# Moving the attention's branch products of the first half ahead of the gMLP's spatial products

### What does this kernel compute?

```python
def gmlp_branch(p, g_v, w_s, b_s):
    B, L, _ = p.shape
    u, v = jnp.split(jax.nn.gelu(p), 2, axis=-1)
    v = rms_norm(v, g_v).reshape(B, L // GM_CHUNK, GM_CHUNK, GM_GROUPS, GM_GROUP_W)
    s = jnp.einsum('gij,bnjgc->bnigc', w_s, v) + jnp.swapaxes(b_s, 0, 1)[:, :, None]
    return u * s.reshape(B, L, GM_WIDTH)

def merge_branches(a, b, m, p_gate, w_pa, w_pb, w_pc, w_out):
    ga, gb, gm = jnp.split(jax.nn.sigmoid(p_gate), N_BRANCH, axis=-1)
    y = ga * (a @ w_pa) + gb * (b @ w_pb) + gm * (m @ w_pc)
    return y @ w_out
```

### What does the change do?

The four attention products of the first half leave the loop of 12. Two of them run behind the last `y_back` (Hyena's way back) and ahead of the turns of gMLP, and the other two between the turns and the spatial products. They use PSUM banks 6 and 7, ScalarE evacuates them to a buffer `br_a` of their own (`arena` 52 to 60 KB), in both halves of the merge, and the loop of the first half has the eight products of Hyena and gMLP left. The wait for `b_done` and `m_done` ahead of the loop stays. Its chunk numbers fall by four, so the banks of what follows stay the same.

```diff
@@ -190,6 +190,11 @@
 
         br, sig = f32v(16, 40, n=3, m=4), f32v(40, 44, n=2)
         ylo4, yhi4 = pair(44, 4), pair(0, 4)
+        br_a = f32v(52, 60, n=4)
+
+        def branch_of(b, j):
+            return br_a[:, j] if b == 0 else br[:, b, j]
+
 
         lgT = kb(44, 46)
         sorted_y = kb(0, 41).rearrange("p (k t) -> p k t", k=KD)
@@ -805,6 +810,19 @@
                 gv_sums()
                 y_back(n // 256 - 1)
 
+                def early_branch(j):
+
+                    slot = unit(8)
+                    if j < 2:
+                        pe.wait_ge(*after("gm_gelu", l, 3))
+                        pe.wait_ge(*after("a_done", l, HEADS // 2 - 1, ng - 1))
+                    else:
+                        pe.wait_ge(*after("early_branch_copied", l, j - 2))
+                    project(ps[6 + j % 2][:, 0:n], slot, 512, j * P, j * P + P, n, nk=4, act=aT).then_inc(*now("early_branch_mm", l, j))
+
+                early_branch(0)
+                early_branch(1)
+
 
                 pe.wait_ge(*after("gv_normed", l))
                 pe.wait_ge(*after("uR_copied", l, n // 256 - 1))
@@ -815,6 +833,8 @@
                     for c in range(2):
                         last = nc.tensor.transpose(ps[bk][:, c * P:c * P + P], vn[:, c, tc * P:tc * P + P], ident[:])
                     last.then_inc(*now("gv_turned", l, tc))
+                early_branch(2)
+                early_branch(3)
                 pe.wait_ge(*(after("const_loaded", 9) if l == 0 else after("spatial_loaded", l, 1)))
                 pe.wait_ge(*after("gm_gelu", l, 3))
                 pe.wait_ge(*after("vR_copied", l, n // P - 1))
@@ -840,6 +860,8 @@
                         pe.wait_ge(*after("vR_copied", l, n // P - 1))
                     for b, (act, nk, base) in enumerate(((aT, 4, 0), (bT, 2, 2048), (mT, 2, 3072))):
                         for j in range(4):
+                            if half == 0 and b == 0:
+                                continue
                             if chunk >= 4:
                                 pe.wait_ge(*after("merge_evac", l, chunk - 4))
                             last = project(ps[chunk % 4][:, 0:n], s, 512, j * P, j * P + P, n, nk=nk, base=base, act=act)
@@ -1275,19 +1297,30 @@
                             f(gsq[:, c, 0:n], gl[:, 2 + c, 0:n], ACT.Square).then_inc(*now("gv_sq", l, c))
                 act.wait_ge(*after("gv_sum", l, 1))
                 rsqrt([(grs[:, 0:n], ps[0][:, 0:n], 1.0 / GM, slice(None), now("gv_rsqrt", l))])
+                def early_branch_copy(j):
+
+                    act.wait_ge(*after("early_branch_mm", l, j))
+                    f(branch_of(0, j)[:, 0:n], ps[6 + j % 2][:, 0:n], ACT.Copy).then_inc(*now("early_branch_copied", l, j))
+
+                early_branch_copy(0)
+                early_branch_copy(1)
                 for tc in range(n // P):
                     act.wait_ge(*after("gv_turned", l, tc))
                     f(vR[:, tc, :], ps[(1, 2)[tc % 2]][:, 0:256], ACT.Copy).then_inc(*now("vR_copied", l, tc))
+                early_branch_copy(2)
+                early_branch_copy(3)
 
 
                 chunk = 0
                 for half in range(2):
                     for b in range(3):
                         for j in range(4):
+                            if half == 0 and b == 0:
+                                continue
                             act.wait_ge(*after("branch_mm", l, half, b, j))
-                            if b == 0 and j == 0:
+                            if b == 1 - half and j == 0:
                                 act.wait_ge(*(after("m_done", l, 1) if half == 0 else after("y_ready", l, 3)))
-                            f(br[:, b, j, 0:n], ps[chunk % 4][:, 0:n], ACT.Copy).then_inc(*now("merge_evac", l, chunk))
+                            f(branch_of(b, j)[:, 0:n], ps[chunk % 4][:, 0:n], ACT.Copy).then_inc(*now("merge_evac", l, chunk))
                             chunk += 1
                     for b in range(3):
                         group = 9 + 4 * half + b
@@ -1787,7 +1820,7 @@
                 chunk = 0
                 for half in range(2):
                     y = ylo4 if half == 0 else yhi4
-                    chunk += 12
+                    chunk += (8, 12)[half]
                     for b in range(3):
                         group = 9 + 4 * half + b
                         for p in range(where(l, group) + 1, where(l, group + 1) + 1 - (half and b == 2)):
@@ -1796,13 +1829,13 @@
                             dve.wait_ge(*after("merge_evac", l, chunk))
                             chunk += 1
                             g = half * 12 + b * 4 + j
-                            tt(br[:, b, j, 0:n], br[:, b, j, 0:n], sig[:, g % 2, 0:n], ALU.mult).then_inc(*now("gated", l, g))
+                            tt(branch_of(b, j)[:, 0:n], branch_of(b, j)[:, 0:n], sig[:, g % 2, 0:n], ALU.mult).then_inc(*now("gated", l, g))
                             if b == 2:
                                 dve.wait_ge(*after("gated", l, g))
-                                link(tt(br[:, 0, j, 0:n], br[:, 0, j, 0:n], br[:, 1, j, 0:n], ALU.add))
-                                link(tt(br[:, 0, j, 0:n], br[:, 0, j, 0:n], br[:, 2, j, 0:n], ALU.add))
-                                link(nc.vector.tensor_copy(y[:, j, 0, 0:n], br[:, 0, j, 0:n]))
-                                tt(y[:, j, 1, 0:n], br[:, 0, j, 0:n], y[:, j, 0, 0:n], ALU.subtract).then_inc(*now("y_ready", l, 4 * half + j))
+                                link(tt(branch_of(0, j)[:, 0:n], branch_of(0, j)[:, 0:n], branch_of(1, j)[:, 0:n], ALU.add))
+                                link(tt(branch_of(0, j)[:, 0:n], branch_of(0, j)[:, 0:n], branch_of(2, j)[:, 0:n], ALU.add))
+                                link(nc.vector.tensor_copy(y[:, j, 0, 0:n], branch_of(0, j)[:, 0:n]))
+                                tt(y[:, j, 1, 0:n], branch_of(0, j)[:, 0:n], y[:, j, 0, 0:n], ALU.subtract).then_inc(*now("y_ready", l, 4 * half + j))
                     for p in range(*((where(l, 12) + 1, where(l, 13) + 1) if half == 0 else (where(l, 16), where(l, 17) + 1))):
                         split_at(l, p)
 
@@ -1819,7 +1852,7 @@
                     dve.wait_ge(*after("out_mm", l, c))
                     for st in range(ns):
                         cs = slice(st * 256, st * 256 + 256)
-                        last = stt(xT[:, c, cs], ps[(48 + c) % 4][:, cs], modc[:, 16 + c, st:st + 1], xT[:, c, cs], ALU.mult, ALU.add)
+                        last = stt(xT[:, c, cs], ps[(44 + c) % 4][:, cs], modc[:, 16 + c, st:st + 1], xT[:, c, cs], ALU.mult, ALU.add)
                         if st < ns - 1:
                             link(last)
                     last.then_inc(*now("x_mixed", l, c))
```

### What does the profiler show before the change?

How to read it: one execution, slowest core, us unless ns; L and a number is a source line. 1 busy time by engine, 2 the same in 40 slices (tenths; PEclk the granted TensorE clock), 3 DMA queues, 4 the chain that set the end, 5 groups by cost and what they waited for, 6 DMA issues and landing times.

```text
span 1786.5 us, 37739 instructions
## 1 busy us (share of the span) xinstructions
PE 1405.3 (79%) x16121; PEld 1043.8 (58%) x16122; DVE 1108.7 (62%) x1340; ACT 983.0 (55%) x1059; POOL 10.0 (1%) x20
## 2 busy tenths in 40 slices
PE   3598899799988679999994845968789856676664
PEld 1345555444443379999994423546678636666663
DVE  3534545346481766888882455455657667899972
ACT  3746543245441647878781256544456356888871
POOL 1000000000000000000000000000000000000000
PEclk9798999999989789999997956979899867988886
DMA  8311204055551107999981433222637514999980
GB/s 303 126 48 41 100 1 142 1 188 190 188 184 54 55 3 288 347 357 345 344 293 48 144 127 116 76 95 81 226 131 278 205 33 156 393 394 395 395 304 25
DMA packets 148590, 322.43 MB, mean 180 GB/s; under 512 B 4730, under 2 KB 16478, under 8 KB 148496
## 3 DMA queue, kind: packets, MB, share of 16 engines
q1 hardware_dynamic: 147296, 317.20, 49.3%
q0 software_dynamic: 1200, 3.87, 0.6%
HBM read 320.00 MB, written 1.05 MB: 180 GB/s over the span
## 4 chain that ended last, share of the span: by engine, by line
PE 56%; DVE 16%; ACT 12%; DMA 10%; issue 4%; DVEq 1%; SPq 0%; ACTq 0%
PE banks L478 55%; DVE wlo L1454 9%; DMA stage<-in_moe_w_up 9%; ACT whi L1055 6%; ACT arena L1055 5%; DVE arena L1454 3%; DMA stage<-in_w_mod 1%; DVE arena L1462 1%; ACT L1055 1%; ACT h L1055 1%; PE banks L1026 1%; DVE xT L1462 0%; DVEq L2018 0%; DVE arena L1458 0%; DVEq L2017 0%
## 5 line engine op out<-in xcount | busy, mean ns | idle before, releaser
L1454 DVE TENSOR_TENSOR wlo<-stage,whi 128x2048 bf16<-128x2048 f32 (+3 forms) x252 | 670.3, 2690 | 220.3 <-ACT whi L1055 220.1
L478 PE MATMUL banks<-arena,whi 128*128 128x144 bf16 (+3 forms) x6656 | 593.5, 227 | 128.6 <-DVE wlo L1454 100.6
L1055 ACT ACTIVATE whi<-stage 128x2048 bf16<-128x2048 f32 (+3 forms) x252 | 553.1, 2224 | 40.2 <-DMA stage<-in_moe_w_gate 18.0
L478 PEld LDWEIGHTS banks<-arena,whi 128*128 128x128 bf16 x6656 | 468.6, 103 | 171.5 <-issue 96.9
L478 PE MATMUL banks<-arena,wlo 128*128 128x144 bf16 (+3 forms) x3328 | 550.5, 227 | 1.5 <-issue 1.5
L1055 ACT ACTIVATE arena<-banks 128x512 f32<-128x512 f32 (+4 forms) x355 | 180.3, 533 | 445.0 <-PE banks L478 391.3
L478 PE MATMUL banks<-arena 128*128 128x128 bf16 (+8 forms) x1544 | 260.0, 330 | 108.4 <-DVE arena L1458 33.1
L478 PEld LDWEIGHTS banks<-arena,wlo 128*128 128x128 bf16 x3328 | 332.3, 103 | 21.0 <-issue 4.5
L478 PE MATMUL banks<-h,whi 128*128 128x512 bf16 (+1 forms) x1248 | 299.9, 334 | 37.7 <-DVE h L1454 35.5
L478 PEld LDWEIGHTS banks<-arena 128*128 128x128 bf16 (+4 forms) x1544 | 167.1, 150 | 185.1 <-issue 69.2
L478 PE MATMUL banks<-h,wlo 128*128 128x512 bf16 (+1 forms) x624 | 208.2, 334 | 0.0
(11 more groups left out here) (146 smaller groups left out, 822.7 us busy)
## 6 DMA issues: line engine op xcount, KB each, us to landing
stage<-in_moe_w_gate SPq DMA_DIRECT2D x64, 1024.0 KB, 9.6
stage<-in_moe_w_up SPq DMA_DIRECT2D x64, 1024.0 KB, 7.9
stage<-in_moe_w_down SPq DMA_DIRECT2D x64, 1024.0 KB, 8.5
stage<-in_w_mod SPq DMA_DIRECT2D x24, 2048.0 KB, 9.0
stage<-in_w_in SPq DMA_DIRECT2D x14, 2048.0 KB, 7.9
stage<-in_w_out SPq DMA_DIRECT2D x4, 2048.0 KB, 8.8
stage<-in_w_in SPq DMA_DIRECT2D x6, 1024.0 KB, 5.5
stage<-in_w_pa SPq DMA_DIRECT2D x4, 1024.0 KB, 5.1
```

The costliest lines, as they stand in the source:

```text
L478: return nc.tensor.matmul(o, a, b, start=start, stop=stop)
L1055: return nc.scalar.activation(o, i, func, **kw)
L1454: return nc.vector.tensor_tensor(o, a, b, op)
```

### How fast was the old version?

| | |
|---|---|
| median of three runs | 1789.85 us |
| the profiled execution, its own time | 1788.29 us |
| span of the profiled execution | 1786.5 us |
| TensorE matmuls busy | 1405.3 us (79%) |
| VectorE busy | 1108.7 us (62%) |
| ScalarE busy | 983.0 us (55%) |
| chain that ended last: PE, DVE, ACT, DMA, issue | 56%, 16%, 12%, 10%, 4% |
| mean granted TensorE clock | 0.889 |

### What was expected?

TensorE was taken to set the end, with VectorE's gMLP tail between spatial products and merge. Sums: 2 us with both tails at half clock, 4 if layer 1 escapes, 7 if both; 4.2 us taken, hence 1785.6 us, range 1782.3 to 1788.6.

### Faster or slower?

The kernel needs nearly the same time, 0.32% less.

| | before | changed |
|---|---|---|
| median of 10 runs each | 1789.81 us | 1784.72 us |
| lowest to highest | 1787.33 to 1794.37 | 1780.93 to 1787.00 |
| the profiled execution: time, span | 1788.29, 1786.5 us | 1780.93, 1779.1 us |
| mean granted TensorE clock of the profile | 0.889 | 0.890 |

The ratio is 0.9968 (95% interval 0.9959 to 0.9978): 5.7 us less by the ratio, 5.1 us by the medians. The profiled execution of the changed kernel is its fastest, 3.8 us under its median, so the difference of the two spans (7.4 us) is larger than what the change brought. What follows compares stretches of the program, in several traces.

The account below looks back on a forecast made before the run.

Parts of the forecast that it names:

- The tail stays empty: TensorE's idle gMLP tail, 4.5 us in layer 0 and 4.8 us in layer 1, is not filled by the change.
- Layer 0 gives nearly nothing: Layer 0's loop starts 3.2 us earlier; if TensorE falls to 1.2 GHz in the tail again, the gain is nearly 0.
- Layer 1 at half clock gives 2.0 us: Layer 1's loop of the merge: a gain of 2.0 us where the half clock comes again, instead of 3.8 us.
- the low case: Both layers' tails bring the half clock again: 2 us gained in all.
- Layer 1 escapes the half clock: Layer 1's loop gains 3.8 us, as TensorE's idle time shrinks to about 3 us and the fall is less sure.
- middle case: Half clock behind layer 0's tail but not layer 1's: 4 us gained in all.
- What follows passes the gain on as it is: Behind the merge, a chain of TensorE, ScalarE and VectorE takes the gain on; no size of its own.
- The strongest way to slower: Moved products at half clock cost up to 10 us in layer 0, 5 us in layer 1; a third of that gives 1793.

### Why was the prediction right in its time, and where a step missed?

The main cause of the measured gain of 5.1 us is the new order in layer 1. The change made in layer 1 alone took 1785.4 us, against 1790.5 us before; made in layer 0 alone, 1789.6 us with a ratio of 1.0000 (0.9988 to 1.0012). How it works is seen for 2.1 to 2.4 us of it. Before the change, VectorE was still at Hyena's last split when TensorE had the gMLP's spatial products done, and took up the bias 2.5 us after they began; the attention products then stood behind the whole gMLP tail. With 5.2 us of them moved ahead of the spatial products, part of that work hides under VectorE's Hyena tail. The other half of the gain is not in this stretch; the traces put it behind these products, and its cause stays open. Below, the stage is the time from the start of the last `y_back` to the end of the first half's branch products.

- **The tail stays empty.** Foretold, and so: TensorE rested 4.49 us ahead of the loop in layer 0, as before (4.51), and 3.17 us in layer 1.
- **Layer 0 gives nearly nothing.** Foretold: spatial products 10 us later, the loop 7.05 us behind them, and a half clock that takes the gain back. Measured: 10.0 us, 7.05 us, and no change of the time clear of noise. With the tails filled by matmuls that compute nothing the order was worth 0.4 us there.
- **Layer 1 at half clock gives 2.0 us.** Foretold as the low case, and it is what the stage shows: 25.55 us with the old order (the kernel with the change in layer 0 alone) and 23.43 us with the new one where the clock fell in both, 2.1 us; 23.06 and 20.66 us with the tails filled, 2.4 us.
- **Layer 1 escapes the half clock.** This step missed. The prediction took a middle case of about 4 us in all, in which layer 1 gives 3.8 us, since TensorE's rest shrinks to 3 us there. The rest did shrink, to 3.17 us, and the clock fell all the same: 27 matmuls at half clock at the head of the loop (5.7 us) instead of 18 (3.6 us), so the stage paid 2.9 us where the middle case had nothing. The slower `y_back` (1.7 us more than in the trace of before) is no part of the change: with the old order it was as slow in three traces of four. The clock fell in that short rest although TensorE had worked without a pause for 12.2 us ahead of it, from 1284.99 to 1297.15 us, the last 8.2 of it at full clock (1.00 granted over 1288.90 to 1297.10 us). The foretold 1785.6 us was met (1784.7) with one term too high in the stage, 3.8 us where it measured 2.1 to 2.4, and one left out behind it; that the two nearly make up for each other is luck.
- **What follows passes the gain on as it is.** The prediction put nothing more behind the branch products. This was too plain. From the end of layer 1's branch products to the end, the same instructions took 475.0 us on the mean of four traces with the old order and 472.4 us with the new. A gain there is likely from the timed runs (5 us where the stage shows 2.1 to 2.4), but four traces a side that spread by 3 us don't settle it, and 1.8 of the 2.6 us arise only in the last 125 us of the kernel.
- **The strongest way to slower**, the clock falling earlier so that the moved products run at half pace, did not come: 53 matmuls in 5.70 us in layer 1 at a granted clock of 1.00.

Keeping TensorE busy in the two tails of the kernel before, with 20 matmuls in each that compute nothing, was worth 5.4 and 5.7 us in two timings. The trace of before gives 5.1 us for its slow matmuls behind the tails (15 at 0.21 us and 18 at 0.107 us too much). The sums are alike, the places are not: in the trace of the filled kernel layer 0's stage gained 2.9 us, layer 1's nothing, and the stretch between them 3.3 us.

Layer 0's old order took 36.4 us from `y_back` to the end of its branch products in one trace and 34.9 us in another. The Trainium skill, "TensorE: Matmul & The Clock Gate", Part 1, says that the monitor behind the clock gate runs freely, without regard to the kernel's start, so that the number of slow matmuls differs by run; these traces agree, for behind the same old order and the same tail 15 matmuls ran at half clock in the first of these traces and 9 in the second.

### What carries over to other kernels?

Moving work ahead of a tail does not fill it: ask, for each idle stretch, which waits stand ahead of the work that could run in it, and put the work between the product that feeds the tail and the wait for its result. With the same four products behind the spatial products, where VectorE works at the tail, the kernel took 1771.6 us, 13 us less than with them ahead. And a pair of traces is one draw of the clock each: here the pair put the gain in layer 0, and the two kernels with one layer changed put it in layer 1.

### What did the runs show of the hardware?

The kernel before has TensorE at rest for 4.5 us in layer 0 and 4.9 us in layer 1. Setting 20 matmuls that compute nothing into each took 5.4 us off the kernel (ratio 0.9970, 0.9960 to 0.9981), though the waits stayed. In layer 1 of the changed kernel the clock fell within a rest of 3.17 us (0.82 granted over 3.10 us of it), so a rest a third shorter was no safeguard. In `y_back` of the same layer it fell (0.68 granted over 1284.90 to 1290.20 us) though TensorE had worked without a pause from 1270.31 to 1282.20 us, at full clock over the last 6.6 us of it (1.00 granted over 1275.40 to 1282.00 us), and rested only 1.25 and 0.40 us between there and `y_back`; the longer of the two stands here:

```profile
1283.46 1.13 PE L483 MATMUL banks<-arena,ones 128*128 128x256 f32 x4 [1.25 <-ACT arena L1077]
```

And it fell with hardly a rest at all. With the change in layer 1 alone and the tails filled, TensorE worked from 1301.75 us on with no rest over 0.26 us, but from 1317.9 to 1319.7 us on products of two and four columns. The clock was at full over 1317.70 to 1320.80 us and at half right behind:

```profile
1317.70:1320.80 3.10, 2.84 (x76) 2.55 (x75) 2.93 (x4) 0.50 (x2) 0.00 (x0) 1.00 1.02 388
1320.80:1324.20 3.40, 3.40 (x19) 2.47 (x17) 0.68 (x2) 3.40 (x2) 0.00 (x0) 0.53 1.05 391
```

Behind the same products in the kernel before with its tails filled it stayed at full:

```profile
1321.90:1325.30 3.40, 3.40 (x34) 3.05 (x32) 0.73 (x2) 3.40 (x2) 0.00 (x0) 1.00 1.05 388
```

So the same instructions are followed by a fall in one trace and by none in another. What decides it is not shown.

The Trainium skill, "TensorE: Matmul & The Clock Gate", section "HAM oscillation", tells of a kernel whose clock fell again and again over its waits for DMA; here the waits are for VectorE, and the rests of 4.5 to 4.9 us agree, while the falls in `y_back` and behind the narrow products had no long rest ahead of them.
